# Chunk attention and gated convolution on eight cores: five score fills per head pair in batches that run across pairs, and PV placed by readiness

**Profiler page.** One profiled execution on the slowest core, in us unless ns is written; L12 is line 12 of the kernel. 1 busy time (PEld: TensorE's weight loads), 2 busy tenths in 40 slices (PEclk: granted clock), 3 DMA queues, 4 the chain that ended last, 5 costly groups with the idle time before them and its releaser, 6 DMA issues.

```text
span 1319.2 us, 27272 instructions; the slowest of 8 cores (1314.4 to 1319.2 us)
## 1 busy us (share of the span) xinstructions
PE 1270.9 (96%) x8146; PEld 594.1 (45%) x8308; DVE 944.5 (72%) x1671; ACT 743.9 (56%) x1134; POOL 518.7 (39%) x780
## 2 busy tenths in 40 slices
PE   5989999999999999999999999999999999999996
PEld 3434444444444444444444444444444444444442
DVE  2489977858578585875958678585885868676476
ACT  4765565556545565655654556565563556556563
POOL 4465543424324343433423334243433334333243
PEclk9989999999999999999999999999999999999998
DMA  9993323322222331232312224131232313222012
GB/s 290 323 263 84 86 78 86 88 58 74 60 77 81 89 87 27 83 86 73 89 41 73 85 77 97 59 88 41 81 89 73 88 46 84 69 77 49 25 57 73
DMA packets 126000, 117.15 MB, mean 89 GB/s; under 512 B 103200, under 2 KB 103200, under 8 KB 125728
## 3 DMA queue, kind: packets, MB, share of 16 engines
q1 hardware_dynamic: 125856, 115.40, 30.6%
HBM read 57.69 MB, written 33.55 MB: 69 GB/s over the span
## 4 chain that ended last, share of the span: by engine, by line
PE 86%; issue 3%; DMA 3%; DVE 3%; ACT 2%; POOL 1%; SPq 1%; POOLq 0%; DVEq 0%; ACTq 0%
PE mm L623 43%; PE mm L634 17%; PE mm L737 16%; PE pv L926 5%; PE sc L882 5%; DMA xs<-x 2%; DMA xnT<-xhb 1%; DMA vA<-w_in 1%; PE mm L810 1%; DVE tz L687 1%; DVE PT L913 0%; DVE xs L559 0%; SPq L959 0%; ACT PT L892 0%; POOL ytok L950 0%
## 5 line engine op out<-in xcount | busy, mean ns | idle before, releaser
L623 PE MATMUL mm<-xnT,w_in_sb 128*128 128x512 bf16 x2972 | 714.9, 380 | 10.5 <-DVE tz L687 3.2
L623 PEld LDWEIGHTS mm<-xnT,w_in_sb 128*128 128x128 bf16 x3072 | 285.6, 98 | 309.1 <-issue 40.2
L892 ACT ACTIVATE PT<-sc 128x768 bf16<-128x768 f32 (+1 forms) x336 | 285.1, 879 | 139.8 <-PE sc L882 139.4
L634 PE MATMUL mm<-w_in_sb,xnT 128*128 128x512 bf16 x996 | 235.2, 379 | 4.1 <-DVE gate L664 1.8
L737 PE MATMUL mm<-w_out_sb,yT 128*128 128x512 bf16 x927 | 227.7, 379 | 1.4 <-issue 0.5
L926 PE MATMUL pv<-vA,PT 128*128 128x65 bf16 x2240 | 196.0, 193 | 7.8 <-ACT pvs L936 3.7
L926 PEld LDWEIGHTS pv<-vA,PT 128*128 128x128 bf16 x2240 | 147.9, 98 | 116.1 <-issue 13.9
L943 POOL TENSOR_TENSOR pvs<-pvs,rden 128x256 f32<-128x256 f32 x128 | 93.1, 727 | 256.9 <-DVE rden L942 198.5
L634 PEld LDWEIGHTS mm<-w_in_sb,xnT 128*128 128x128 bf16 x1024 | 95.2, 98 | 113.2 <-issue 10.7
L913 DVE TENSOR_TENSOR PT<-PT,etab 128x512 bf16<-128x512 bf16 (+1 forms) x304 | 107.8, 381 | 42.5 <-ACT PT L892 22.8
L737 PEld LDWEIGHTS mm<-w_out_sb,yT 128*128 128x128 bf16 x960 | 89.2, 98 | 92.1 <-issue 9.8
(11 more groups left out here) (90 smaller groups left out, 1203.6 us busy)
## 6 DMA issues: line engine op xcount, KB each, us to landing
xs<-x SPq DMA_DIRECT2D x64, 512.0 KB, 3.6
out<-xs SPq DMA_DIRECT2D x60, 512.0 KB, 3.0
xs<-w_in SPq DMA_DIRECT2D x20, 512.0 KB, 12.9
g1bc_sb<-w_in SPq DMA_DIRECT2D x4, 512.0 KB, 12.7
b1bc_sb<-w_in SPq DMA_DIRECT2D x4, 512.0 KB, 14.1
vA<-w_in SPq DMA_DIRECT2D x4, 512.0 KB, 13.4
yT<-ytok SPq DMA_TRANSPOSE x128, 2.3
out<-xs SPq DMA_DIRECT2D x8, 256.0 KB, 2.1
```

What stands on the lines that cost most here:

```text
L623: P.op("pe", lambda e, i=i, kc=kc: e.matmul(mm[i][:, :], lhsT=w_in_sb[:, kc, c0:c0 + 128], rhs=xnT[:, sl, kc, :], start=(kc == 0), stop=(k ...
L634: P.op("pe", lambda e, i=i, kc=kc, t=t, c0=c0: e.matmul(mm[i][:, :], lhsT=xnT[:, sl, kc, t * 128:(t + 1) * 128], rhs=w_in_sb[:, kc, c0:c0 ...
L892: P.op("act", lambda e, x=x, j0=j0, w=w: e.activation(out=PT[:, :, OFF[j0]:OFF[j0] + w], in_=sc[x][:, :, 0:w], func=AF.Exp, scale=0.125), ...
```

**Starting point.**

- median of 3 runs: 1319.31 us
- profiled execution, own time: 1320.75 us
- its span, slowest core: 1319.2 us (cores 1314.4 to 1319.2)
- TensorE matmul busy: 1270.9 us, 96%
- VectorE, ScalarE, GpSimd busy: 944.5 us (72%), 743.9 us (56%), 518.7 us (39%)
- TensorE's share of the chain of waits: 86%
- granted TensorE clock, mean of a core: 0.994 to 0.997

**Computes.**

```python
x = layer_norm(x, ln0_g, ln0_b)
q, k, v, z_a, bg, cg, h, z_c = split(x @ w_in, 8)          # 512 wide each
# 8 heads of 64; a chunk of 64 queries sees its own and 8 earlier chunks of keys
s = q_chunk @ k_band.T / 8 + rel_bias[clip(i - j, -128, 128)]
y_att  = (softmax(s) @ v_band) * silu(z_a)
y_conv = bg * causal_depthwise_conv3(cg * h) * silu(z_c)
x = layer_norm(ALPHA * x + concat(y_att, y_conv) @ w_out, ln_g, ln_b)
```

**Patch.** The scores of a pair are grouped in five fills instead of six, each 512 columns wide in a block with a predecessor; a list of all fills of a block is cut into batches of two without regard to pairs, so that a block with a predecessor has ten batches instead of twelve and a first block six instead of eight. PT becomes a ring of six slots of one fill each. The corner is cleared by one memset per tile instead of one per two tiles. PV matmuls are marked as fillers: TensorE's order is no longer fixed for them, and the scheduler puts up to three behind a projection once their inputs are estimated to be there with 0.6 us to spare. Operations that TensorE waits for get 0.8 us more slack in their priority. ytok holds two pairs at a time, and the two input tiles that used it at the start use gate.

```diff
-OFF = [64 * sum(NQ[:j]) for j in range(8)]
-PTW = 64 * sum(NQ)
+FILLS = [(0, 2), (3,), (4,), (1, 6), (5, 7)]
+NSC = 6
+SLACK = 0.8
+PTE = 0.0
+DYN = True
+SPARE = 0.6
+LU = 2
+PVLAST = [(11.5, (0, 1), 0), (17, (2,), None), (20, (3,), 1)]
+PVPOS = [(11.5, (0, 1), 0), (23, (2,), None), (31, (3,), 1)]
...
+        self.nodes[-1]["fill"] = fill
...
+                gap = 0.0 if n["eng"] == "pe" and nd["eng"] == "pe" else nd["lat"] + LAT + (SLACK if n["eng"] == "pe" else 0.0)
...
-        pe = [k for k, n in enumerate(nodes) if n["eng"] == "pe"]
-        pi = 0
+        pe = [k for k, n in enumerate(nodes) if n["eng"] == "pe" and not n["fill"]]
+        fl = [k for k, n in enumerate(nodes) if n["eng"] == "pe" and n["fill"]]
+        pi = fi = room = 0
...
-                    if pi < len(pe) and not left[pe[pi]]:
-                        s = max(free[e], ready[pe[pi]])
-                    else:
+                    sm = max(free[e], ready[pe[pi]]) if pi < len(pe) and not left[pe[pi]] else None
+                    sf = max(free[e], ready[fl[fi]]) if fi < len(fl) and not left[fl[fi]] else None
+                    if sm is None and sf is None:
                         continue
+                    filler = sm is None or (sf is not None and (
+                        sf < sm if room <= 0 else max(free[e], solid[fl[fi]] + SPARE) <= sm))
+                    s = sf if filler else sm
...
+            if e == "pe" and filler:
+                k = fl[fi]
+                fi += 1
+                room -= 1
+            elif e == "pe":
                 k = pe[pi]
                 pi += 1
                 behind = s - nodes[k]["alap"]
+                if nodes[k]["us"] > 0.2:
+                    room = 3
...
+                if e == "pe" and nodes[m]["eng"] == "pe":
+                    ready[m] = max(ready[m], s)
+                else:
+                    ready[m] = max(ready[m], end + LAT)
+                    solid[m] = max(solid[m], end + LAT)
...
-    PT = sb("PT", [128, 2, PTW], BF16)
+    PT = sb("PT", [128, NSC, 2, 512], BF16)
...
-    ytok = sb("ytok", [128, TPB, 512], BF16)
+    ytok = sb("ytok", [128, TPB, 256], BF16)
...
-            return ytok[:, 2 * (t - 2):2 * (t - 2) + 2, :].rearrange("p a c -> p (a c)"), "yh%d" % t
+            return gate[:, 1, 2 * (t - 2):2 * (t - 2) + 2, :].rearrange("p a c -> p (a c)"), "gate1_%d" % t
...
-    BATCH = [[(0, 1), (2,)], [(3,), (4,)], [(5,), (6, 7)]]
-
-    def qk_batch(b, pair, nb, has_prev):
-
+    filled = [0]
+    where = {}
+    made = {}
+    owner = {}
+
+    def fills_of(has_prev):
+        out = []
+        for pair in range(4):
+            for grp in FILLS:
+                grp = tuple(j for j in grp if has_prev or j >= 4)
+                if grp:
+                    out.append((pair, grp))
+        return out
+
+    def qk_batch(batch, b):
         pump_pv(1000)
-        if not has_prev and nb == 0:
-            return
         sl = b % 2
-        ends = []
-        for x, grp in enumerate(BATCH[nb]):
-            if not has_prev and grp[0] < 4:
-                continue
+        for x, (pair, grp) in enumerate(batch):
             coff = 0
             for j in grp:
                 n = NQ[j] * 64
                 ks = sl if j >= 4 else 1 - sl
                 kt = j % 4
                 for hh in range(2):
-                    P.op("pe", lambda e, x=x, n=n, coff=coff, ks=ks, kt=kt, hh=hh, j=j: e.matmul(
+                    P.op("pe", lambda e, x=x, n=n, coff=coff, ks=ks, kt=kt, hh=hh, j=j, pair=pair: e.matmul(
                         sc[x][:, hh, coff:coff + n],
                         lhsT=kT[64 * hh:64 * hh + 64, ks, pair, kt * 128:(kt + 1) * 128],
                         rhs=qT[64 * hh:64 * hh + 64, pair, LO[j] * 64:(HI[j] + 1) * 64], start=True, stop=True),
                         reads=["kT%d_%d" % (ks, pair), "qT%d" % pair], writes=["sc%d" % x],
-                        us=n / 2400.0 + 0.002 if hh else (0.194 if not ends and coff == 0 else 0.004))
+                        us=n / 2400.0 + 0.002 if hh else (0.194 if x == 0 and coff == 0 else 0.004))
                 coff += n
-            ends.append((x, grp, coff))
-        for x, grp, w in ends:
-            j0 = grp[0]
-            P.op("act", lambda e, x=x, j0=j0, w=w: e.activation(
-                out=PT[:, :, OFF[j0]:OFF[j0] + w], in_=sc[x][:, :, 0:w], func=AF.Exp, scale=0.125),
-                reads=["sc%d" % x], writes=["PT%d" % j for j in grp], us=t_act(2 * w))
-            if 3 in grp or 1 in grp:
-                c0 = OFF[0] + 64 if 1 in grp else OFF[2] + 5 * 64
-                st = OFF[1] + 192 - c0 if 1 in grp else OFF[3] + 7 * 64 - c0
-                P.op("pool", lambda e, c0=c0, st=st: e.memset(
-                    PT[0:64, :, c0:c0 + 2 * st].rearrange("p h (a c) -> p h a c", c=st)[:, :, :, 0:64], 0.0),
-                    writes=["PT%d" % j for j in ((0, 1) if 1 in grp else (2, 3))], us=0.3)
+        for x, (pair, grp) in enumerate(batch):
+            sp = filled[0] % NSC
+            filled[0] += 1
+            owner[sp] = filled[0]
+            w = 64 * sum(NQ[j] for j in grp)
+            both = ["PT%da" % sp, "PT%db" % sp]
+            P.op("act", lambda e, x=x, sp=sp, w=w: e.activation(
+                out=PT[:, sp, :, 0:w], in_=sc[x][:, :, 0:w], func=AF.Exp, scale=0.125),
+                reads=["sc%d" % x], writes=both, us=t_act(2 * w))
+            coff = 0
+            for i, j in enumerate(grp):
+                where[pair, j] = (sp, coff, both if len(grp) == 1 else both[i:i + 1])
+                made[pair, j] = (b, filled[0])
+                coff += NQ[j] * 64
+            for j in grp:
+                if j < 4:
+                    sp, c0, rs = where[pair, j]
+                    c0 += NQ[j] * 64 - 64
+                    P.op("pool", lambda e, sp=sp, c0=c0: e.memset(PT[0:64, sp, :, c0:c0 + 64], 0.0),
+                         writes=rs, us=0.2)
             for j in grp:
                 if j >= 3:
                     near_bias(pair, j)
...
+                assert made[pair, j] == (b, owner[where[pair, j][0]])
+                assert j < 3 or biased[pair, j] == made[pair, j]
                 ks = sl if j >= 4 else 1 - sl
-                a0 = OFF[j] + (2 * t - LO[j]) * 64
-                P.op("pe", lambda e, j=j, ks=ks, a0=a0, hh=hh, idx=idx: e.matmul(
-                    pv[:, t % 2, hh, 0:65], lhsT=PT[:, hh, a0:a0 + 128],
+                sp, coff, rs = where[pair, j]
+                a0 = coff + (2 * t - LO[j]) * 64
+                P.op("pe", lambda e, j=j, ks=ks, sp=sp, a0=a0, hh=hh, idx=idx: e.matmul(
+                    pv[:, t % 2, hh, 0:65], lhsT=PT[:, sp, hh, a0:a0 + 128],
                     rhs=vA[:, ks, j % 4, 2 * pair + hh, 0:65], start=(idx == 0), stop=(idx == len(items) - 1)),
-                    reads=["PT%d" % j, "v%d_%d" % (ks, j % 4)], writes=["pv"], us=0.03)
+                    reads=rs + ["v%d_%d" % (ks, j % 4)], writes=["pv"], us=0.03, fill=DYN)
...
-        S = 8 * nu / 12.0 if nxt is not None else 8 * (nu - 3) / 12.35
+        fl = fills_of(has_prev)
+        nbat = (len(fl) + 1) // 2
+        S = 8 * nu / nbat if nxt is not None else 8 * (nu - LU) / (nbat + 0.3)
         base[0] = pos_now[0]
-        for s in range(12):
-            at(s * S, lambda s=s: qk_batch(b, s // 3, s % 3, has_prev))
+        for k in range(nbat):
+            at(k * S, lambda k=k: qk_batch(fl[2 * k:2 * k + 2], b))
         for p in range(4):
-            z = (3 * p + 2) * S
-            at(z + 0.42 * S, lambda p=p: pvq.append(pv_stage(b, p, (0, 1), 0, has_prev)))
-            at(z + 0.86 * S, lambda p=p: pvq.append(pv_stage(b, p, (2,), None, has_prev)))
-            at(z + 1.35 * S, lambda p=p: pvq.append(pv_stage(b, p, (3,), 1, has_prev)))
+            z = max(n for n, f in enumerate(fl) if f[0] == p) // 2 * S
+            for d, tiles, tp in PVPOS if nxt is not None else PVLAST:
+                at(z + d, lambda p=p, tiles=tiles, tp=tp: pvq.append(pv_stage(b, p, tiles, tp, has_prev)))
```

More of the change, by code:

```diff
@@ L82, in _add, with op @@
         self._commit(n, reads, writes)
-    def op(self, eng, fn, reads=(), writes=(), us=0.2):
+    def op(self, eng, fn, reads=(), writes=(), us=0.2, fill=False):
         self._add(eng, fn, reads, writes, us, us + (0.17 if eng == "pe" else 0.0))
+        self.nodes[-1]["fill"] = fill
     def any_op(self, choices, reads=(), writes=()):
@@ L117, in schedule @@
                 nd = nodes[d]
-                gap = 0.0 if n["eng"] == "pe" and nd["eng"] == "pe" else nd["lat"] + LAT
+                gap = 0.0 if n["eng"] == "pe" and nd["eng"] == "pe" else nd["lat"] + LAT + (SLACK if n["eng"] == "pe" else 0.0)
                 nd["alap"] = min(nd["alap"], n["alap"] - gap)
@@ L121, in schedule @@
         ready = [0.0] * len(nodes)
+        solid = [0.0] * len(nodes)
         free = {e: 0.0 for e in ENGS}
         avail = {e: [] for e in ENGS}
-        pe = [k for k, n in enumerate(nodes) if n["eng"] == "pe"]
-        pi = 0
```

(52 more changed lines are left out.)

**After the run.** Change in run time: -0.25%.

The changed kernel takes 1316.63 us (median of 15 runs), the kernel before 1320.13 us in the same number of runs: ratio 0.9975, 95% interval 0.9966 to 0.9983. The change gains 3.5 us, where a gain of 7.5 us had been forecast.

A forecast was written before the change was run, and what follows sets the result against it. TensorE was taken to bound the kernel at every stage touched. From 1319.3 us, 6.7 us for fewer batches and 1 us for shorter waits gave 1311.6 us; the prediction was 1311.8 us, range 1307 to 1317.

The forecast's parts named there:

- TensorE bounds the kernel, and an entry costs 0.21 us: TensorE, busy 96% of the span, is the limit; a score batch costs 0.10 us on entry, 0.11 us on exit.
- 32 batches fewer, 6.7 us less: In TensorE's stream over 16 blocks: 12 batches become 10, in first blocks 8 become 6, saving 6.7 us.
- The whole sum: Whole kernel: 1319.3 us less 6.7 for batches and 1 for waits gives 1311.6 us.
- PV placed by readiness costs the same, and the waits shrink by 1 us: PV matmuls on TensorE still cost 0.09 us for three; waits for pv's copy and bias product shrink by 1 us.
- The start stays as it is: Before the first block's steady stream: the change was to leave the start's time as it was.
- The last projections stay, the halved ytok costs nothing: At the end, last projections keep their time; halved ytok is reused a pair later, long after its 2.3 us transpose.
- The added memsets are off the path, 29 us more on GpSimd: GpSimd, 39% busy, gets 96 more memsets of 0.3 us, 29 us in all, without lengthening the kernel.
- The way to the slower side, stalls by the ring of six and the memsets: TensorE waits 0.2 us in each of 64 pairs, adding 12.8 us: 1324 us; slower by over 0.2% given 0.08.
- The half about the memsets: Slower side, on GpSimd: the added memsets help make TensorE wait, part of the 12.8 us.
- The half about the ring: Slower side, six slots: a pair's third-fill exponential waits for all PV work of the pair before, part of 12.8 us.

**Why the prediction had the direction right and the size wrong.**

**The main cause of the measured gain, and of its size.** TensorE limits the kernel (96% busy). Each entry into the score stream, a place where TensorE goes over from projections or PV matmuls to a batch of score matmuls and back, costs it 0.217 us beside the columns. The change was to take 32 entries away. It took away 19 (176 to 157, counted in the traces), since 13 batches were broken in two by PV matmuls that the new placement put between their score matmuls. With nothing changed but that batches stay whole, the kernel took 1312.3 us where the kernel before took 1319.5 in the same session: 7.2 us gained, against 3.5 us for the changed kernel (1316.63 from 1320.13). That is the forecast gain of 7.5 us but for 0.3, and it shows the main reason why it was missed.

**TensorE bounds the kernel, and an entry costs 0.21 us.** Right: 0.217 us over both traces.

**32 batches fewer, 6.7 us less.** This is the step that failed. "A block with a predecessor goes from 12 batches to 10" counts the calls that make batches, not the entries in TensorE's order. The scheduler of the diff lets PV matmuls in behind any TensorE operation longer than 0.2 us, and a score matmul of 512 columns is given 0.215 us. The term measures 4.1 us with 19 entries; the 13 others cost 2.8 us, and another 0.9 us of stalls went away with them when the batches were made whole.

**The whole sum.** By the two traces, means over the cores, the span fell by 4.4 us where the sum had 7.7: 2.6 us are missing from the entries, 1.6 us were lost to a later start that the forecast had at nothing, and 0.5 us more than forecast came from the stalls (TensorE's waits and its time at the lower clock) and 0.4 us from the end. The timed runs give 3.5 us; one execution against one, as in this sum, is good to about 1 us.

**PV placed by readiness costs the same, and the waits shrink by 1 us.** Three PV matmuls between two projections do cost the same (0.09 us), and stalls and remainder shrank by 1.5 us, so the size was near. That it came out so near is partly luck, as the forecast treated the placement as a side matter. With PV in the program's order the same kernel had 23.8 us of stalls instead of 13.6 and took 1324.0 us (one run), where the kernel before took 1322.1; with the 0.8 us of slack in the priorities taken away as well, 42.4 us of stalls and 1344.0 us. Ten batches with a ring of six gained nothing without placement by readiness. What readiness gives without the slack was not run.

**The start stays as it is.** Wrong: the first projection comes at 20.1 us instead of 18.7 on the mean of the cores, and the settled stream 1.6 us later. The slack does it: the kernel before with only the slack added has its first projection at 20.2 us, and the changed kernel without the slack and with PV in the program's order at 18.2. What that costs at the end is open. The kernel before with the slack took 1320.6 us against 1319.5, ratio 1.0008 with an interval of 0.9998 to 1.0017, and the changed kernel with the slack kept out of the start alone had other orders behind it and took 1322.2 us.

**The last projections stay, the halved ytok costs nothing.** Right in the main: the time behind the last projections went from 12.6 to 12.3 us, and on the core that was read no write to ytok waited for a transpose.

**The added memsets are off the path, 29 us more on GpSimd.** Mostly off the path: they brought a wait of 3.8 us in five places on the core that was read, and the waits for the copy of pv there were 1.4 us less. The load was overrated. A memset of one tile took 198 ns where one of two tiles had taken 305, so GpSimd got 8.7 us more (38.0 instead of 29.3).

**The way to the slower side, stalls by the ring of six and the memsets.** It did not come in the changed kernel. The half about the memsets is real: with the same five fills a pair cut into twelve batches a block, stalls were 32.9 us, 13.5 us of waits for the memsets on the slowest core among them, and the time 1341.3 us. The half about the ring was not seen: there, no idle time of ScalarE before an exponential ended with a PV matmul. The forecast gave this side a small chance and no reason for it; the low waits of the kernel before tell nothing of an arrangement that has not been scheduled yet.

**What to carry to other kernels.**

Where a stream pays for going over to another kind of matmul and back, as here 0.217 us, count these places in the order that is issued, not in the code that asks for groups; a scheduler that fills gaps must be told which operations belong together. A change of priorities meant for one place reorders everything: 0.8 us of slack moved the start by 1.5 us, and a try at limiting it raised the stalls by 7 us. When a small structural gain sits on a full engine, the list of that engine's waits before and after shows whether the gain survived, and a sum of stream, entries and stalls shows where the rest went. Count the time at a lower granted clock apart from the waits.

**What the runs showed of the hardware.**

TensorE's stream is regular enough to be added up by pattern. A projection matmul of 512 columns takes 216 ns, three PV matmuls between two projections add 89 to 92 ns, a lone batch of 1024 columns 643 to 650 ns, and these hold over hundreds of places and over the cores within a few ns. The cost of an entry hardly depends on its neighbours: between two projections it is 0.217 us, right behind three PV matmuls 0.20, and a batch broken by one PV matmul (885 ns in the median for 1024 columns) costs 427 for columns, 30 for PV, and 428, twice an entry.

In the profiled executions before and after, the granted clock fell to 1.2 GHz in the middle of the kernel only where TensorE had just sat idle, and not each time: in the changed kernel a wait of about 2 us near 73 us was followed by it on five of the eight cores and not on the other three. Time at a lower clock cost a core 0.9 us on the mean in the kernel before and 1.7 us in the changed one, and 4.7 us in the run with PV in the program's order and the slack kept.
